# A feed-forward's first turn in another order, and its last kept banks added by transfers

## The chip, the cores and the metric

One core of a Trainium2 chip runs the whole program in one launch. TensorE (PE) multiplies into PSUM, eight banks of 128 x 512 floats; VectorE (DVE), ScalarE (ACT) and GpSimd (POOL) work on SBUF, the first two on PSUM too; SyncE (SP) and GpSimd issue transfers (DMA). The engines run their own queues in the order written and wait for one another by semaphores. The metric is the device time of the launch in microseconds: 1178.3 for the kernel before, the median of 3 runs (1178.07 to 1178.46).

## The reference

Two layers over 256 tokens of width 1024, all float32. Each layer has a feed-forward, a mixer, a cross attention and a second feed-forward:

```python
def swiglu(h, w_gate, w_up, w_down):
    return (jax.nn.silu(h @ w_gate) * (h @ w_up)) @ w_down

for layer in range(DEPTH):
    h = rmsnorm(x, norm_w[layer, 0])
    x = x + 0.5 * swiglu(h, ffn_w_gate[layer, 0], ffn_w_up[layer, 0], ffn_w_down[layer, 0])
    ...    # mixer, cross attention
    h = rmsnorm(x, norm_w[layer, 3])
    x = x + 0.5 * swiglu(h, ffn_w_gate[layer, 1], ffn_w_up[layer, 1], ffn_w_down[layer, 1])
```

So there are four feed-forwards, called f = 0 to 3 in the kernel, with a hidden width of 2816. The change touches these alone.

## The kernel before

**Numbers.** Every weight and activation is split in a high part (`w_hi`, made by ScalarE's copy to fp32r) and a low part (`w_lo`, VectorE's subtraction); a product is high x high + high x low + low x high, three matmuls.

**Turns.** The hidden width is cut into 11 blocks of 256. For each block a chunk of gate weights, one of up weights and one of down weights (1 MB each) is loaded by SyncE into a ring of three slots `raw`. A slot is loaded again when VectorE has made the low part of what was in it (`lo_done`). PE's turn j does the gate product of block j, its up product, and then the down product of block j - 1. Meanwhile ScalarE and VectorE bring the gate out of PSUM (`gate_out` L866, `gate_sum` L1522), scale it (L1527), apply SiLU (L873), bring out the up product (L880, L1533), multiply (L1541) and split the result (`hidden` L885, `hidden_lo` L1549), and they split the chunks of the next turn (L898, L1600 or L1630; L758 and L1376 where chunks are named).

**Mixed down products.** Down products of 6 blocks (f = 0) or 9 (f = 1 to 3) are done with 7 block products in place of 8, from sums of the hidden block's quarters (`gu_sums` L1564, their parts `forms` L891 and L1545) and sums of the weights' quarters (`w_sum` L1558, their parts L931 or L961 and L1624 or L1701). Such a product uses 21 matmuls instead of 24. Banks 4, 5 and 7 go on accumulating; banks 0 to 3 hold terms that are taken out after every turn and summed over the turns in SBUF (`kept`, in `xn`): the first time ScalarE copies them there, later it copies them to `copied` (L909, half 0 is banks 0 and 1, half 1 banks 2 and 3) and GpSimd issues a transfer that adds `copied` into `kept` (L2254). The last time VectorE adds them from PSUM (`mixed_out` L1580, in `turn_read`). When all are in, four `kept_sum` (L1588) and four `kept_added` (L1593) bring them into x.

**The end of a feed-forward.** Block 9's down product and block 10's are plain (24 matmuls each). The last one needs the last hidden block's low part (L1549), and for f = 3 PE does only three of the four parts of block 9's product ahead of it.

**What sets the order.** All orders are written out by hand. Each engine's part is a function `ffn` with `turn` functions in it; semaphore counts tie them together, and a wait holds everything behind it on its engine.

Of the kernel before, what the change touches and what calls it, by code (L numbers as in the profile page):

```python
# [33 lines left out]
FJ = DFF // CW  # L34
# [130 lines left out]
def build(nc, d, out):  # L165
# [3 lines left out]
    with ctx:  # L169
# [343 lines left out]

        def kept_added_at(f, i):

            return (sum(Mixed.COUNT[:f]) - 2 * f + i - 1) * 16

        def w_sums_at(f, i):
            return 4 * mixed_no(f, i) + 4
# [7 lines left out]
        def mixed_mm_at(f, i):  # L527
            return mixed_no(f, i) + 3

        def mixed_read_at(f, i):  # L530
            return 2 * mixed_no(f, i) + 8 * f + 16
# [210 lines left out]
        def _(act):  # L742
# [115 lines left out]
            def ffn(layer, which):  # L858
# [9 lines left out]
                def silu(j):  # L868

                    act.wait_ge(gate_scaled, j + (f * FJ + 1))  # L870
                    if not isinstance(j, int) or j + f:
                        act.wait_ge(mult_done, j + f * FJ)
                    nc.scalar.activation(g_act, gate.rearrange("p m c -> p (m c)"), ACT.Silu).then_inc(silu_done, 1)  # L873
# [14 lines left out]
                def forms(i):  # L888

                    act.wait_ge(gu_summed, i * 3 + (gu_sums_at(f, 0) + 3))  # L890
                    nc.scalar.activation(forms_hi, gu_forms, ACT.Copy).then_inc(gu_hi_done, 1)  # L891
# [42 lines left out]
                if f == 0:  # L934
                    gate_out(0, base + 1)
                    hi_upto(base + 3)
                    squares(0, x, lambda t, h: act.wait_ge(x_in[t], 16))
                    up_out(0, base + 2)
                    act.wait_ge(raw_in[0], landed(3))
                    act.wait_ge(chunks_used, 1)  # L940
                    hi_half(3, 0)
                    hi_half(3, 1)
                    row_copy(0, 5)
                    silu(0)
                    act.wait_ge(raw_in[1], landed(4))
                    act.wait_ge(chunks_used, 2)
                    hi_half(4, 0)
                    hidden(1, gu_hi)
                    hi_half(4, 1)
                else:  # L950
                    hi_upto(base + 3)
                    gate_out(0, base + 1)
                    hi_upto(base + 4)
                    up_out(0, base + 2)
                    row_copy(norm_no(layer, 3 * which), 5)
                    silu(0)
                    act.wait_ge(w_summed, w_sums_at(f, 0) + 2)
                    hi_upto(base + 5)
                    forms(0)
                    act.wait_ge(w_summed, w_sums_at(f, 0) + 4)  # L960
                    nc.scalar.activation(Mixed.w_hi, Mixed.w_sums, ACT.Copy).then_inc(w_sums_hi, 1)  # L961
                if f == 0:

                    turn(1)
                    turn(2, lambda c: mem_hi(range(3 * c, min(3 * c + 3, KT))))
                    turn(3, lambda c: c and squares(1, mem_rows, lambda t, h: act.wait_ge(mem_in, 16), tiles=(c - 1,)),
                         mixed=0)
# [4 lines left out]
                turn(first + 2, mixed=2, out=1, added=True)  # L972
                with act.Fori(3, Mixed.COUNT[f]) as i:
                    turn(i + first, mixed=i, out=i - 1, added=True)
                if f == 0:
                    turn(FJ - 2, small_tables)
                else:
                    turn(FJ - 2)
                made[0] = base + FFN_CHUNKS - 1
                gate_out(FJ - 1, base + FFN_CHUNKS - 3)  # L980
                hi_upto(base + FFN_CHUNKS)
# [379 lines left out]
        def _(dve):  # L1361
# [154 lines left out]
            def ffn(layer, which):  # L1516
                f, base = 2 * layer + which, at["ffn", layer, which]

                def gate_sum(j):

                    dve.wait_ge(gate_copied, j + (f * FJ + 1))
                    V.tensor_tensor(gate, gate_lo, ps[:, 0:2, 0:SEQ], ALU.add).then_inc(gate_read, 1)  # L1522
# [46 lines left out]
                    gu_sum(i, 1, gu_forms[:, 5, :], gu_forms[:, 2, :], gu_forms[:, 1, :], ALU.add)  # L1569
                    gu_sum(i, 2, gu_forms[:, 6, :], gu_forms[:, 3, :], gu_forms[:, 5, :], ALU.subtract)  # L1570

                def mixed_out(i, half, count):

                    if half == 0:
                        dve.wait_ge(mixed_mm, mixed_mm_at(f, i) + 1)
                    else:
                        dve.wait_ge(chunks_used, count)
                    dve.wait_ge(kept_added_in[half], kept_added_at(f, i))
                    kept = Mixed.kept[half]
                    V.tensor_tensor(kept, kept, ps[:, 2 * half:2 * half + 2, :], ALU.add).then_inc(mixed_read, 1)  # L1580

                def kept(q):
                    return Mixed.kept[q // 2][:, q % 2, :]

# [38 lines left out]
                    dve.wait_ge(w_sums_hi, i + (w_sums_hi_at(f, 0) + 1))  # L1623
                    V.tensor_tensor(Mixed.w_lo, Mixed.w_sums, Mixed.w_hi.bitcast(F32), ALU.subtract).then_inc(lo_done, 1)  # L1624

                def turn_read(j, i):

                    def split(m):
                        dve.wait_ge(hi_done, (j - 1) * 3 + (m + 1))
                        V.tensor_tensor(w_lo[:, m % RING, :], raw[:, m % RING, :],  # L1630
                                        w_hi[:, m % RING, :].bitcast(F32), ALU.subtract).then_inc(lo_done, 1)

                    gate_sum(j)
                    gate_scale(j)
                    split(base + 2 + RING)
                    up_sum(j)
                    product(j)
                    dve.wait_ge(mixed_read, mixed_read_at(f, i))
                    mixed_out(i, 0, None)
                    split(base + 3 + RING)  # L1640
                    mixed_out(i, 1, j * 3 + (base + 2))
                    hidden_lo(j, gu_hi, gu_lo)
                    split(base + 4 + RING)

                def turn(j, between=lambda c: None):

                    def split(m):
# [19 lines left out]
                if f == 0:  # L1667
                    gate_sum(0)
                    lo_upto(base + 3)
                    up_sum(0)  # L1670
                    lo_half(3, 0)
                else:
                    n, m = base + 4, (base + 4) % RING
                    lo_upto(base + 3)
                    gate_sum(0)
                    dve.wait_ge(raw_in[m], landed(n))
                    w_sum(0, 0, Mixed.w_sums[:, 0, :], slot[:, 2, :], slot[:, 0, :], ALU.add)
                    dve.wait_ge(w_summed, w_sums_at(f, 0) + 1)
                    w_sum(0, 1, slot[:, 0, :], slot[:, 1, :], slot[:, 0, :], ALU.subtract)
                    lo_upto(base + 4)  # L1680
                    up_sum(0)
                    w_sum(0, 2, Mixed.w_sums[:, 1, :], slot[:, 2, :], slot[:, 0, :], ALU.subtract)
                    w_sum(0, 3, Mixed.w_sums[:, 2, :], slot[:, 3, :], Mixed.w_sums[:, 1, :], ALU.subtract)
                dve.wait_ge(row_read, row_no(norm_no(layer, 3 * which)))
                gate_scale(0)
                if f == 0:
                    lo_half(3, 1)
                    product(0)
                    lo_half(4, 0)
                    hidden_lo(0, gu_hi, gu_lo)  # L1690
                    lo_half(4, 1)
                else:
                    product(0)
                    dve.wait_ge(mult_done, f * FJ + 1)
                    gu_sums(0)
                    dve.wait_ge(hi_done, n + 1)
                    V.tensor_tensor(w_lo[:, m, :], raw[:, m, :], w_hi[:, m, :].bitcast(F32),
                                    ALU.subtract).then_inc(down_split, 1)
                    forms_low(0)
                    dve.wait_ge(w_sums_hi, w_sums_hi_at(f, 0) + 1)  # L1700
                    V.tensor_tensor(Mixed.w_lo, Mixed.w_sums, Mixed.w_hi.bitcast(F32), ALU.subtract).then_inc(lo_done, 1)  # L1701
                first = Mixed.TURN[f]
                if f == 0:
                    turn(1)
# [1 line left out]
                    turn_mixed(first, 0)  # L1706
                with dve.Fori(1, Mixed.COUNT[f]) as i:
                    turn_mixed(i + first, i)
                turn_read(FJ - 2, Mixed.COUNT[f] - 1)
                if f == 0:  # L1710
                    small_tables(2)
                made[0] = base + FFN_CHUNKS - 1
                kept_sum(0, 2, 0)
                kept_sum(1, 3, 2)
                gate_sum(FJ - 1)
                gate_scale(FJ - 1)
                kept_sum(2, 2, 1)
                kept_sum(3, 1, 3)
                dve.wait_ge(half_done, HALF_DONE[norm_no(layer, 3 * which)])
                kept_added(0, 1, 0)  # L1720
                lo_upto(base + FFN_CHUNKS)
                if f < 3:
                    kept_added(1, 1, 3)
                up_sum(FJ - 1)
# [440 lines left out]
        def _(pool):  # L2165
# [80 lines left out]

            def ffn(f):

                for i in range(2, Mixed.COUNT[f]):
                    for half in range(2):  # L2250
                        pool.wait_ge(mixed_read, mixed_read_at(f, i - 1) + half + 1)
                        if f or i > 2:
                            pool.wait_ge(kept_added_in[half], kept_added_at(f, i - 1))
                        pool.dma_start(Mixed.kept[half], Mixed.copied[half],  # L2254
                                       accum_op=ALU.add).then_inc(kept_added_in[half], 16)
# [888 lines left out]
```

## Time and profile before

| | |
|---|---|
| median of 3 runs | 1178.3 us |
| the profiled execution | 1176.1 us, span 1174.3 us |
| PE, matmuls | 1164.5 us busy, 99% of the span |
| VectorE | 997.6 us, 85% |
| ScalarE | 759.0 us, 65% |
| GpSimd | 146.8 us, 13% |
| chain that ended last | PE 95%, VectorE 3%, transfers 1%, issue 1% |
| PE's granted clock | 0.998 of 2.4 GHz over the span |

Matmuls are pipelined, so a busy PE is not one at its peak; whether it waits is better read from the starts of its instructions. Times inside the span are microseconds from its start.

### The profile page before, as it was taken

To read this page: it belongs to the slowest core of one execution; us is meant where nothing else is said; L and a number is where in the kernel's file an instruction comes from. 1 tells how busy PE (TensorE), PEld (TensorE's weight loads), DVE (VectorE), ACT (ScalarE), POOL (GpSimd) and SP (SyncE) were. 2 spreads that over 40 slices of the span, in tenths; PEclk is the share of its full clock that TensorE was granted. 3 is DMA by queue.
4 is the path that set the end of the run, shared out by engine and by line. 5 is a ranking of instruction groups with operands and counts; after the bars stand their busy time and mean duration, and the time that the engine had idled before them with its cause. 6 is when DMAs were issued, how large, how long until landed. Compare 5 with 4: busy or idle time off the path is not lost.

```text
span 1174.3 us, 17919 instructions
## 1 busy us (share of the span) xinstructions
PE 1164.5 (99%) x6742; PEld 1018.1 (87%) x6742; DVE 997.6 (85%) x1166; ACT 759.0 (65%) x972; POOL 146.8 (13%) x147
## 2 busy tenths in 40 slices
PE   9999999999999999999999999999999999999997
PEld 8888889889989888888888888889987898888886
DVE  6789997875657699999989999987786576999997
ACT  7677766753557567777567767654676656667763
POOL 1000121420142010111010101010012122011000
PEclk9999999999999999999999999999999999999999
DMA  9968985454344457999755999846633435589991
GB/s 322 333 194 232 276 241 180 150 185 139 139 147 174 143 179 205 262 275 272 237 179 172 266 278 257 257 145 200 215 109 108 160 113 162 194 242 271 269 268 59
DMA packets 171207, 241.05 MB, mean 205 GB/s; under 512 B 15632, under 2 KB 139920, under 8 KB 171024
## 3 DMA queue, kind: packets, MB, share of 16 engines
q1 hardware_dynamic: 163664, 213.30, 55.1%
q0 software_dynamic: 7344, 26.74, 11.9%
q8 instruction: 36, 0.59, 0.2%
q10 hardware_dynamic: 144, 0.26, 0.1%
q14 instruction: 19, 0.16, 0.0%
HBM read 213.02 MB, written 1.05 MB: 182 GB/s over the span
## 4 chain that ended last, share of the span: by engine, by line
PE 95%; DVE 3%; DMA 1%; issue 1%; ACT 0%; POOL 0%; POOLq 0%; DVEq 0%; ACTq 0%
PE ps L2320 28%; PE ps L2327 15%; PE ps L2299 15%; PE ps L2300 14%; PE ps L2301 14%; PE ps L2402 1%; DMA raw<-in_ffn_w_down 1%; DVE w_parts L1376 1%; PE ps L3053 1%; PE ps L2909 1%; PE ps L2589 1%; PE ps L3089 0%; PE ps L3076 0%; DVE hT L1408 0%; PE ps L3014 0%
## 5 line engine op out<-in xcount | busy, mean ns | idle before, releaser
L2320 PE MATMUL ps<-hT,w_parts 128*128 128x512 f32 x1568 | 374.9, 391 | 0.1
L2320 PEld LDWEIGHTS ps<-hT,w_parts 128*128 128x128 f32 x1568 | 290.0, 188 | 58.3 <-issue 0.5
L1376 DVE TENSOR_TENSOR w_parts<-raw,w_parts 128x2048 fp32r<-128x2048 f32 x82 | 189.2, 2317 | 53.6 <-ACT w_parts L758 53.5
L758 ACT ACTIVATE w_parts<-raw 128x2048 fp32r<-128x2048 f32 x85 | 162.3, 1920 | 73.2 <-PE ps L2301 70.2
L2327 PEld LDWEIGHTS ps<-hT,w_parts 128*128 128x128 f32 x1568 | 201.5, 191 | 7.9
L2327 PE MATMUL ps<-hT,w_parts 128*128 128x256 f32 x1568 | 204.1, 283 | 0.0
L898 ACT ACTIVATE w_parts<-raw 128x2048 fp32r<-128x2048 f32 x78 | 148.9, 1909 | 0.7 <-DMA raw<-in_ffn_w_gate 0.5
L1600 DVE TENSOR_TENSOR w_parts<-raw,w_parts 128x2048 fp32r<-128x2048 f32 x60 | 137.0, 2284 | 0.4 <-ACT w_parts L898 0.4
L2254 POOL DMA_DIRECT2D xn<-arena x50 | 43.4, 868 | 498.8 <-ACT arena L909 498.8
L2299 PE MATMUL ps<-w_parts,hT 128*128 128x512 f32 (+1 forms) x240 | 91.0, 379 | 0.0
L2301 PE MATMUL ps<-w_parts,hT 128*128 128x512 f32 (+1 forms) x240 | 90.1, 375 | 0.0
L2300 PE MATMUL ps<-w_parts,hT 128*128 128x512 f32 (+1 forms) x240 | 90.0, 375 | 0.0
L2299 PE MATMUL ps<-w_parts,arena_r 128*128 128x512 f32 x188 | 73.9, 393 | 2.4 <-DVE mixed_parts L1701 1.2
L931 ACT ACTIVATE mixed_parts<-arena 128x1536 fp32r<-128x1536 f32 x30 | 44.8, 1492 | 47.2 <-DVE arena L1558 47.2
L2300 PE MATMUL ps<-w_parts,arena_r 128*128 128x512 f32 x188 | 73.6, 391 | 0.0
L2301 PE MATMUL ps<-w_parts,arena_r 128*128 128x512 f32 x188 | 73.2, 389 | 0.0
L1621 DVE TENSOR_TENSOR w_parts<-raw,w_parts 128x2048 fp32r<-128x2048 f32 x30 | 68.5, 2283 | 0.0
L873 ACT ACTIVATE arena<-arena 128x512 f32<-128x512 f32 x44 | 27.8, 632 | 54.8 <-DVE arena L1527 54.8
L909 ACT ACTIVATE arena<-ps 128x1024 f32<-128x1024 f32 x50 | 51.0, 1019 | 15.0 <-PE ps L2301 14.9
L929 ACT ACTIVATE w_parts<-raw 128x2048 fp32r<-128x2048 f32 x30 | 57.2, 1907 | 0.0
L2299 PEld LDWEIGHTS ps<-w_parts,hT 128*128 128x128 f32 x240 | 45.2, 188 | 8.5 <-DVE hT L1485 0.4
L1624 DVE TENSOR_TENSOR mixed_parts<-arena,mixed_parts 128x1536 fp32r<-128x1536 f32 x30 | 52.5, 1750 | 0.0
(368 smaller groups left out, 2190.8 us busy)
## 6 DMA issues: line engine op xcount, KB each, us to landing
raw<-in_ffn_w_down SPq DMA_DIRECT2D x44, 1024.0 KB, 6.2
raw<-in_ffn_w_gate SPq DMA_DIRECT2D x43, 1024.0 KB, 5.9
raw<-in_ffn_w_up SPq DMA_DIRECT2D x43, 1024.0 KB, 7.8
xn<-arena POOLq DMA_DIRECT2D x50, 512.0 KB, 6.7
raw<-in_xattn_wkv SPq DMA_DIRECT2D x16, 1024.0 KB, 5.3
raw<-in_even_w_in SPq DMA_DIRECT2D x13, 1024.0 KB, 5.0
raw<-in_xattn_wq SPq DMA_DIRECT2D x8, 1024.0 KB, 5.2
raw<-in_xattn_wo SPq DMA_DIRECT2D x8, 1024.0 KB, 5.3
```

Source lines behind the costliest of these rows:

```text
L758: ins = nc.scalar.activation(hi, src, ACT.Copy)
L898: nc.scalar.activation(w_hi[:, m % RING, :], raw[:, m % RING, :], ACT.Copy).then_inc(hi_done, 1)
L929: nc.scalar.activation(w_hi[:, m, :], raw[:, m, :], ACT.Copy).then_inc(hi_done, 1)
L1376: ins = V.tensor_tensor(lo, src, hi.bitcast(F32), ALU.subtract)
L1600: V.tensor_tensor(w_lo[:, m % RING, :], raw[:, m % RING, :], w_hi[:, m % RING, :].bitcast(F32), ALU.subtract).then_inc(lo_done, 1)
L1621: V.tensor_tensor(w_lo[:, m, :], raw[:, m, :], w_hi[:, m, :].bitcast(F32), ALU.subtract).then_inc(down_split, 1)
L1624: V.tensor_tensor(Mixed.w_lo, Mixed.w_sums, Mixed.w_hi.bitcast(F32), ALU.subtract).then_inc(lo_done, 1)
L2299: mm(dst, l_hi, r_hi, start=start, stop=False)
L2300: mm(dst, l_hi, r_lo, start=False, stop=False)
L2301: return mm(dst, l_lo, r_hi, start=False, stop=stop)
L2320: mm(ps[:, bank0 + m, :], cols(w_hi, n, k, CW, m * P, (m + 1) * P), hT[:, k, :, :].rearrange("p a c -> p (a c)"), start=k == 0, stop=False)
L2327: last = mm(ps[:, bank0 + m, SEQ:], cols(w_lo, n, k, CW, m * P, (m + 1) * P), hT[:, k, 0, :], start=False, stop=k == KT - 1)
```

## The change

It has three parts.

1. **First turn of f = 1, 2 and 3.** VectorE splits chunk 3 ahead of the first weight sums and not behind them, scales the gate before the third and fourth weight sums, splits the down chunk before the product, and makes the weight sums' low part before that of the hidden block's forms. ScalarE copies the down chunk before SiLU and the weight sums before the forms.
2. **Last kept banks of every feed-forward.** VectorE's `mixed_out` and `turn_read` are gone; the turn is a plain one on VectorE. ScalarE copies the banks to `copied` as in the turns before, and GpSimd issues one more pair of transfers per feed-forward (58 in all, 50 before).
3. **The four sums.** They stood on both sides of the last gate's sum and scaling. Now all stand behind, after a wait for both transfers; one update of x and the split of the last down chunk come right after the first sum.

The diff's core:

```diff
 (ScalarE, ffn, f > 0)
                     row_copy(norm_no(layer, 3 * which), 5)
-                    silu(0)
                     act.wait_ge(w_summed, w_sums_at(f, 0) + 2)
                     hi_upto(base + 5)
-                    forms(0)
+                    silu(0)
                     act.wait_ge(w_summed, w_sums_at(f, 0) + 4)
                     nc.scalar.activation(Mixed.w_hi, Mixed.w_sums, ACT.Copy).then_inc(w_sums_hi, 1)
+                    forms(0)
...
-                if f == 0:
-                    turn(FJ - 2, small_tables)
-                else:
-                    turn(FJ - 2)
+                turn(FJ - 2, small_tables if f == 0 else lambda c: None, out=Mixed.COUNT[f] - 1, added=True)
 (VectorE, ffn)
...
-                turn_read(FJ - 2, Mixed.COUNT[f] - 1)
+                turn(FJ - 2)
                 if f == 0:
                     small_tables(2)
                 made[0] = base + FFN_CHUNKS - 1
-                kept_sum(0, 2, 0)
-                kept_sum(1, 3, 2)
                 gate_sum(FJ - 1)
                 gate_scale(FJ - 1)
-                kept_sum(2, 2, 1)
-                kept_sum(3, 1, 3)
+                for half in range(2):
+                    dve.wait_ge(kept_added_in[half], kept_added_at(f, Mixed.COUNT[f]))
+                kept_sum(0, 2, 0)
                 dve.wait_ge(half_done, HALF_DONE[norm_no(layer, 3 * which)])
                 kept_added(0, 1, 0)
                 lo_upto(base + FFN_CHUNKS)
+                kept_sum(1, 3, 2)
+                kept_sum(2, 2, 1)
+                kept_sum(3, 1, 3)
                 if f < 3:
                     kept_added(1, 1, 3)
                 up_sum(FJ - 1)
 (GpSimd, ffn)
-                for i in range(2, Mixed.COUNT[f]):
+                for i in range(2, Mixed.COUNT[f] + 1):
```

VectorE in the first turn of f = 1, before: `w_parts<-raw` is a chunk's low part, `arena<-raw` and `raw<-raw` are weight sums, `arena<-arena,ps` the gate or up sum.

```order
L1376 TENSOR_TENSOR w_parts<-raw,w_parts 128x2048
L1522 TENSOR_TENSOR arena<-arena,ps 128x512
L1558 TENSOR_TENSOR arena<-raw 128x512
L1558 TENSOR_TENSOR raw<-raw 128x512
L1376 TENSOR_TENSOR w_parts<-raw,w_parts 128x2048
L1533 TENSOR_TENSOR arena<-arena,ps 128x512
L1558 TENSOR_TENSOR arena<-raw 128x512
L1558 TENSOR_TENSOR arena<-raw,arena 128x512
L1527 TENSOR_TENSOR arena<-arena 128x512
L1541 TENSOR_TENSOR arena<-arena 128x512
L1564 TENSOR_TENSOR arena<-arena 128x2x128
L1564 TENSOR_TENSOR arena<-arena 128x128 x2
```

The same place in the changed kernel:

```order
L1373 TENSOR_TENSOR w_parts<-raw,w_parts 128x2048
L1519 TENSOR_TENSOR arena<-arena,ps 128x512
L1373 TENSOR_TENSOR w_parts<-raw,w_parts 128x2048
L1555 TENSOR_TENSOR arena<-raw 128x512
L1555 TENSOR_TENSOR raw<-raw 128x512
L1530 TENSOR_TENSOR arena<-arena,ps 128x512
L1524 TENSOR_TENSOR arena<-arena 128x512
L1555 TENSOR_TENSOR arena<-raw 128x512
L1555 TENSOR_TENSOR arena<-raw,arena 128x512
L1662 TENSOR_TENSOR w_parts<-raw,w_parts 128x2048
L1538 TENSOR_TENSOR arena<-arena 128x512
L1561 TENSOR_TENSOR arena<-arena 128x2x128
```

The split of chunk 3 (the second `w_parts<-raw,w_parts` here) moved ahead of the first weight sums, the gate's scaling (L1527, now L1524) ahead of the last two, and the down chunk's split (L1697, now L1662) ahead of the product (L1541, now L1538).

VectorE at the end of f = 1, before, from the last gate's sum to the low half of the last hidden block (`xn<-xn` is a kept sum, `x<-xn` an update of x):

```order
L1522 TENSOR_TENSOR arena<-arena,ps 128x512
L1527 TENSOR_TENSOR arena<-arena 128x512
L1588 TENSOR_TENSOR xn<-xn 128x512 x2
L1593 SCALAR_TENSOR_TENSOR x<-xn,half_rstd,x 128x512
L1376 TENSOR_TENSOR w_parts<-raw,w_parts 128x2048
L1593 SCALAR_TENSOR_TENSOR x<-xn,half_rstd,x 128x512
L1533 TENSOR_TENSOR arena<-arena,ps 128x512
L1541 TENSOR_TENSOR arena<-arena 128x512
L1593 SCALAR_TENSOR_TENSOR x<-xn,half_rstd,x 128x512
L1549 TENSOR_TENSOR mixed_parts<-arena,mixed_parts 128x512
```

The changed kernel, from the same gate sum:

```order
L1519 TENSOR_TENSOR arena<-arena,ps 128x512
L1524 TENSOR_TENSOR arena<-arena 128x512
L1575 TENSOR_TENSOR xn<-xn 128x512
L1580 SCALAR_TENSOR_TENSOR x<-xn,half_rstd,x 128x512
L1373 TENSOR_TENSOR w_parts<-raw,w_parts 128x2048
L1575 TENSOR_TENSOR xn<-xn 128x512 x3
L1580 SCALAR_TENSOR_TENSOR x<-xn,half_rstd,x 128x512
L1530 TENSOR_TENSOR arena<-arena,ps 128x512
L1538 TENSOR_TENSOR arena<-arena 128x512
L1580 SCALAR_TENSOR_TENSOR x<-xn,half_rstd,x 128x512
L1546 TENSOR_TENSOR mixed_parts<-arena,mixed_parts 128x512
```

Two sums that stood ahead of this gate sum now stand behind its scaling with the others, and the first of them carries the wait for the transfers.

ScalarE in the turn of block 9 of f = 1, before (`arena<-ps` 128x512 brings out a gate or up product, 128x1024 a half of the kept banks; `arena_r<-arena` is the hidden block's high part):

```order
L866 ACTIVATE arena<-ps 128x512
L898 ACTIVATE w_parts<-raw 128x2048
L873 ACTIVATE arena<-arena 128x512
L880 ACTIVATE arena<-ps 128x512
L898 ACTIVATE w_parts<-raw 128x2048
L885 ACTIVATE arena_r<-arena 128x512
L898 ACTIVATE w_parts<-raw 128x2048
```

The changed kernel:

```order
L866 ACTIVATE arena<-ps 128x512
L898 ACTIVATE w_parts<-raw 128x2048
L873 ACTIVATE arena<-arena 128x512
L880 ACTIVATE arena<-ps 128x512
L909 ACTIVATE arena<-ps 128x1024
L898 ACTIVATE w_parts<-raw 128x2048
L885 ACTIVATE arena_r<-arena 128x512
L909 ACTIVATE arena<-ps 128x1024
L898 ACTIVATE w_parts<-raw 128x2048
```

A bank copy (L909) now stands ahead of the split of the last up chunk, and one behind the hidden block's copy, ahead of the next split.

## Rows read from the trace of the kernel before

**Rows 1.** Timeline of PE: start, duration, line, operation, count, idle time before.
```profile
426.38 3.92 PE L2320 MATMUL ps<-hT,w_parts 128*128 128x512 f32 x16
...
438.79 0.47 PE L2299 MATMUL ps<-w_parts,arena_r 128*128 128x512 f32 x1 [1.02 <-DVE arena L1522]
...
443.65 3.79 PE L2320 MATMUL ps<-hT,w_parts 128*128 128x512 f32 x16
...
554.90 3.79 PE L2320 MATMUL ps<-hT,w_parts 128*128 128x512 f32 x16
...
570.80 3.79 PE L2320 MATMUL ps<-hT,w_parts 128*128 128x512 f32 x16
...
587.37 0.39 PE L2299 MATMUL ps<-w_parts,mixed_parts 128*128 128x512 f32 x1
...
611.64 3.92 PE L2320 MATMUL ps<-hT,w_parts 128*128 128x512 f32 x16
...
628.09 3.80 PE L2320 MATMUL ps<-hT,w_parts 128*128 128x512 f32 x16
...
1000.06 3.92 PE L2320 MATMUL ps<-hT,w_parts 128*128 128x512 f32 x16
...
1017.62 3.81 PE L2320 MATMUL ps<-hT,w_parts 128*128 128x512 f32 x16
```

**Rows 2.** Timeline of VectorE, first turn of f = 1.
```profile
424.33 0.69 DVE L1558 TENSOR_TENSOR arena<-raw 128x512 f32<-128x512 f32 x1 [1.58 <-DMA raw<-in_ffn_w_down]
...
431.17 0.69 DVE L1541 TENSOR_TENSOR arena<-arena 128x512 f32<-128x512 f32 x1 [0.70 <-ACT arena L873]
...
437.86 0.68 DVE L1522 TENSOR_TENSOR arena<-arena,ps 128x512 f32<-128x512 f32 x1
```

**Rows 3.** Timeline of ScalarE, first turn of f = 1.
```profile
421.30 1.92 ACT L758 ACTIVATE w_parts<-raw 128x2048 fp32r<-128x2048 f32 x1
...
427.11 1.28 ACT L873 ACT_TABLE_LOAD   x1
```

**Rows 4.** Timeline of VectorE, end of f = 1.
```profile
578.50 1.41 DVE L1588 TENSOR_TENSOR xn<-xn 128x512 f32<-128x512 f32 x2
...
580.49 2.29 DVE L1376 TENSOR_TENSOR w_parts<-raw,w_parts 128x2048 fp32r<-128x2048 f32 x1
...
583.36 0.69 DVE L1533 TENSOR_TENSOR arena<-arena,ps 128x512 f32<-128x512 f32 x1
...
585.52 0.69 DVE L1549 TENSOR_TENSOR mixed_parts<-arena,mixed_parts 128x512 fp32r<-128x512 f32 x1
```

**Rows 5.** Timeline of ScalarE, last two turns of f = 1.
```profile
556.04 1.01 ACT L909 ACTIVATE arena<-ps 128x1024 f32<-128x1024 f32 x1
...
571.00 0.63 ACT L885 ACTIVATE arena_r<-arena 128x512 fp32r<-128x512 f32 x1 [2.38 <-PE ps L2301]
```

**Rows 6.** GpSimd's and SyncE's issues; landings of these two, then of all 50.
```profile
557.35 0.87 POOL L2254 DMA_DIRECT2D xn<-arena  x1 [3.37 <-ACT arena L909]
...
557.71 0.37 SPq L689 DMA_DIRECT2D raw<-in_ffn_w_up  x1
...
DMA to landing us min/median/max: 6.9/6.9/6.9
...
1031.72 0.89 POOL L2254 DMA_DIRECT2D xn<-arena  x1 [33.08 <-ACT arena L909]
...
1031.74 0.37 SPq L689 DMA_DIRECT2D raw<-in_ffn_w_gate  x1
...
DMA to landing us min/median/max: 8.9/8.9/8.9
...
DMA to landing us min/median/max: 5.2/6.7/9.1
```

**Rows 7.** PE's last matmul; a window with mean granted clock before the DMA share.
```profile
1167.59 0.28 PE L2301 MATMUL ps<-w_parts,mixed_parts 128*128 128x256 f32 x1
...
1170.00:1170.50 0.50, 0.00 (x0) 0.00 (x0) 0.50 (x2) 0.50 (x1) 0.00 (x0) 0.90 0.99 377
```

More of the change, by code:

```diff
@@ L514, in kept_added_at @@
         def kept_added_at(f, i):
-            return (sum(Mixed.COUNT[:f]) - 2 * f + i - 1) * 16
+            return (sum(Mixed.COUNT[:f]) - f + i - 1) * 16
         def w_sums_at(f, i):
@@ L1570, in gu_sums @@
                     gu_sum(i, 2, gu_forms[:, 6, :], gu_forms[:, 3, :], gu_forms[:, 5, :], ALU.subtract)
[L1572 to L1580, printed above, removed]
                 def kept(q):
@@ L1624, in turn_mixed @@
                     V.tensor_tensor(Mixed.w_lo, Mixed.w_sums, Mixed.w_hi.bitcast(F32), ALU.subtract).then_inc(lo_done, 1)
[L1626 to L1643, printed above, removed]
                 def turn(j, between=lambda c: None):
@@ L1675, in ffn @@
                     gate_sum(0)
+                    lo_upto(base + 4)
                     dve.wait_ge(raw_in[m], landed(n))
@@ L1679, in ffn @@
                     w_sum(0, 1, slot[:, 0, :], slot[:, 1, :], slot[:, 0, :], ALU.subtract)
-                    lo_upto(base + 4)
                     up_sum(0)
-                    w_sum(0, 2, Mixed.w_sums[:, 1, :], slot[:, 2, :], slot[:, 0, :], ALU.subtract)
-                    w_sum(0, 3, Mixed.w_sums[:, 2, :], slot[:, 3, :], Mixed.w_sums[:, 1, :], ALU.subtract)
                 dve.wait_ge(row_read, row_no(norm_no(layer, 3 * which)))
@@ L1692, in ffn @@
                 else:
+                    w_sum(0, 2, Mixed.w_sums[:, 1, :], slot[:, 2, :], slot[:, 0, :], ALU.subtract)
+                    w_sum(0, 3, Mixed.w_sums[:, 2, :], slot[:, 3, :], Mixed.w_sums[:, 1, :], ALU.subtract)
+                    dve.wait_ge(hi_done, n + 1)
+                    V.tensor_tensor(w_lo[:, m, :], raw[:, m, :], w_hi[:, m, :].bitcast(F32),
+                                    ALU.subtract).then_inc(down_split, 1)
                     product(0)
@@ L1695, in ffn @@
                     gu_sums(0)
[L1696 to L1699, printed above, removed]
                     dve.wait_ge(w_sums_hi, w_sums_hi_at(f, 0) + 1)
                     V.tensor_tensor(Mixed.w_lo, Mixed.w_sums, Mixed.w_hi.bitcast(F32), ALU.subtract).then_inc(lo_done, 1)
+                    forms_low(0)
                 first = Mixed.TURN[f]
```

## The prediction

> **What bounds the kernel now.** I read the page first: the matrix engine (PE) is busy almost the whole span, so a change elsewhere can only take away or add gaps on PE. Then I read PE's timeline for gaps. A turn of a feed-forward is 15.90 us from one gate product to the next (554.90 to 570.80), of which the last 4.8 are the mixed down product; that is the pace with no gap [rows 1]. The first turns of the three later feed-forwards are longer: 426.38 to 443.65 is 17.27, 611.64 to 628.09 is 16.45, 1000.06 to 1017.62 is 17.56. About 0.1 of each is the slower restart after the small row products (3.92 against 3.79 for 16 matmuls), so 1.26 + 0.44 + 1.55 = 3.25 us are lost there. What is waited for stands in the second row: PE resumes at 438.79 after VectorE's gate sum L1522, which starts at 437.86 [rows 1, 2]. The first feed-forward has no such turn. Last I read what VectorE, ScalarE, the transfers and PE do between the last mixed product (it ends at 570.80 in the second feed-forward) and the final down product at 587.37: 16.57 us of gate, up and down products without a gap [rows 1, 4].
>
> **Part 1, the first turn in the other order (three feed-forwards).** VectorE runs the same 15 operations up to the gate sum of hidden block 1. What goes is idle time: 1.58 us in which it stood before the first weight sum until a load landed, and 0.70 before the product until ScalarE's SiLU was done [rows 2]. The split of chunk 3 now fills the first gap. It needs ScalarE's copy (421.30 + 1.92 = 423.22) while VectorE is free at 422.7, so about 0.5 of new idle remains [rows 3]. Net 1.58 + 0.70 - 0.5 = 1.8 us earlier: the gate sum starts near 436.1, and PE, which followed its start by 0.9 (437.86 to 438.79), could go on at 437.0. It is free at 437.8 (438.79 less the 1.02 it stood) [rows 1, 2]. That leaves 0.8 of slack where there was a wait. On ScalarE the copy of the next chunk (1.9) and then the table load (1.28, which ran in idle time at 427.11 and now stands behind that copy) come ahead of SiLU [rows 3]. SiLU then ends at about 427.1 + 1.9 + 1.3 + 0.6 = 430.9, and VectorE by then has two weight sums and a split of 2.3 to do, until 431.7; nothing waits. Behind it, the weight sums' high part is copied before the forms, so both are ready when VectorE asks. Gain: the whole 3.25. Its bounds are 0 (something else comes as late) and 3.5 (a little of the lag reaches the second turn too).
>
> **Part 2, the last kept banks by ScalarE and a transfer (all four feed-forwards).** Removed from VectorE: two additions out of PSUM. They lay in the last turn but one, where VectorE gets ahead of PE; what comes behind them is bound by PE's products, so removing them gains nothing. Added on ScalarE: two copies of 1.0 us, in a stretch where it stood idle for 2.38 us before 571.00 and longer behind it [rows 5]. PE needs the first two banks at 570.80; the copy, at the place it has in the loop turns, ends near 568.7. So these cost nothing. The cost is in the transfer. Half 1 can be copied when PE's mixed product is over: ScalarE's hidden copy at 571.00, the bank copy behind it, its end near 572.55, and GpSimd issues 0.3 later, as in the loop (556.04 + 1.01 to 557.35): 572.85, that is 2.05 behind the end of the mixed product [rows 5, 6].
>
> **Part 3, the sums behind the last gate and a wait for that transfer.** In VectorE's queue behind the new wait stand: four sums, three of the updates of x, the split of the last down chunk, the up sum, the product and the low half of the hidden block. PE's final product waits for the last of these. From the first sum to the up sum it took 4.86 us (578.50 to 583.36, in it the 2.29 of the split); two more sums now stand inside, 0.61 each without a dependence between neighbours: 6.0. From the up sum to the low half it is 2.2 (583.36 to 585.52), and from the start of such an operation to PE's start 0.9 (437.86 to 438.79). So PE starts 9.1 us after the wait ends [rows 1, 2, 4]. With landing time L, counted from issue, the stall per stage end is 2.05 + L + 9.1 - 16.57 = L - 5.4. If the transfer is never late, VectorE starts where it is done with the gate, 578.50 or 7.70 after the mixed product, and the stall is 7.70 + 9.1 - 16.57 = 0.2.
>
> So everything hangs on L. Over 50 transfers it was 5.2 to 9.1, median 6.7 [rows 6]. It follows the weight load issued beside it. With the load 0.36 us behind the transfer (557.71 against 557.35) L was 6.9; with 0.02 behind (1031.74 against 1031.72) it was 8.9 [rows 6]. In the last turn the load that comes next waits for VectorE's split of the last up chunk. That waits for ScalarE's copy, which now stands behind the bank copy of half 0. From the first two banks of the mixed product (about 567.5): bank copy to 568.6, chunk copy (1.9) to 570.5, split (2.3) to 572.8, load issued at 572.87. That is a tie with the transfer at 572.85, hence the row of the tie and not the median: I take 8.6, with 7.4 to 9.1 as what a shift of some tenths does. Stall 3.2 each for feed-forwards two and three. In the first, two small table copies on ScalarE push the bank copy some 0.3 back, which the load does not share; the longer way and the shorter L cancel, 3.2 again. In the last feed-forward no load follows, L is near its low end of 5.2, PE comes a quarter product (1.4) earlier and one update fewer (0.7) stands in the way: 2.05 + 5.2 + 8.4 - 15.2 = 0.45; I take 0.4, as PE stands a little there already.
>
> **Sum.** -3.25 + 3 x 3.2 + 0.4 = +6.75 us. The profiled execution took 1176.1 (span 1174.3), 2.2 less than the median of the runs, 1178.3. I add the sum to the median: 1185.0.
>
> **Rivals.** (a) *The transfer behaves as in the loop:* the load slips behind it by 0.4 or more, L is 5.7 to 6.9. For it: half 1 had such values in most loop turns. Against it: there VectorE was late with the split and so held the load back. At 6.5 the stalls are 3 x 1.1 + 0.7 = 4.0, net +0.75: 1179.0 (1176.7 to 1180.3 for the two ends). A gain and a loss that cancel.
> (b) *Not slower: the transfer is hidden altogether.* Place: VectorE's wait ahead of the first sum. It decides below L = 5.6, where the landing falls before 578.50. Then the stalls are 3 x 0.2 + 0.4 = 1.0, net -2.25: 1176.0. Only the lowest of the 50 landings are this short [rows 6].
> By the Trainium skill, "DMA: Bandwidth & Descriptors", section "Anatomy of one DMA — SWDGE (gpsimd) path", a transfer issued there takes 2.0 us plus its bytes over 436 thousand a microsecond, by estimate 3.2 us for these 512 KB, and by that rule (b) would hold. The trace has 5.2 at the least, so I side with the rows.
> (c) *The clock.* After PE's last matmul (1167.59 + 0.28) the granted clock fell from its upper level, 2.4 GHz, to 1.2 GHz: the half microsecond from 1170.00 has a mean of 0.90, so it fell near 1170.4, 2.5 us after the end [rows 7]. A stall of 3.2 is longer than that; the stalls of before, about 1 us, are not. No row shows PE working at the lower level after a stall. If it stays as long as it took to fall, half of 2.5 is lost per fall; for three of them, 3.8 more: 1188.8.
> (d) *The first turn doesn't get faster,* because ScalarE's new order puts the table load or the forms in the way; with part 2 as forecast: 1178.3 + 10.0 = 1188.3. Against it: the 0.8 us of slack worked out above.
>
> **Chances.** Forecast 0.47 (its own range 1181.5 to 1187, from L of 7.4 to 9.1), (a) 0.23, (b) 0.07, (c) 0.18, (d) 0.05. Two runs of this kernel can be told apart from about 0.2%, 2.4 us. Faster by more than that: part of (b) and the edge of (a), 0.06. Within: most of (a), the rest of (b), 0.21. Slower: 0.73. The range leaves out (b) and the upper part of (c): 1177.5 to 1189.5.
>
> **What would show it.** Right: in the first turns PE goes from up to mixed product without a gap, and from gate to gate they take 16.0; VectorE shows idle time behind the last gate's scaling until a transfer into the kept banks lands, some 3 us in feed-forwards one to three and next to none in the last; PE stands about 3 us before the final down product of these three, and ScalarE's hidden copy there is late. The landing of the last half-1 transfer should be near 8.6, its weight load issued within 0.1 us of it. Wrong: landings under 7 there, a gap left in the first turns, or a granted clock of 0.5 behind the stalls.

## The result

The changed kernel takes 1188.93 us, the median of 4 runs (1185.85 to 1192.59); the kernel before took 1178.18 beside it (4 runs, 1177.03 to 1178.46). The ratio is 1.0098, with a 95% interval of 1.0078 to 1.0117: 10.75 us slower where the forecast was 6.75. The slower side was right, the size too small: 1188.93 lies at the upper end of the range (the ratio on the 1178.3 that the forecast started from gives 1189.8, just above it), and near the time of rival (c), the clock, which had a chance of 0.18.

| | before | after |
|---|---|---|
| profiled execution | 1176.1, span 1174.3 | 1192.59, span 1190.8 |
| PE's granted clock, mean | 0.998 | 0.991 |
| turn from the first gate product of f = 1 to the next | 17.27 | 16.02 |
| PE's wait ahead of the final down product, f = 0, 1, 2, 3 | none of 0.25 or more | 4.40, 3.33, 3.29, 0.61 |

**The first turns.** PE's timeline of the changed kernel (start, duration, engine, line, operation; in square brackets how long the engine stood idle before and what released it), the first turn of f = 1, which answers to [rows 1]:

```profile
433.87 3.92 PE L2290 MATMUL ps<-hT,w_parts 128*128 128x512 f32 x16
...
449.89 0.39 PE L2290 MATMUL ps<-hT,w_parts 128*128 128x512 f32 x1
```

From gate to gate it is 449.89 - 433.87 = 16.02, and no row in between has a bracket; the wait of 1.02 at 438.79 of [rows 1] is gone. The last first turn, 1017.40 to 1033.42, is 16.02 as well.

**The end of f = 1.** The two transfers' issues beside the loads (GpSimd's and SyncE's timelines), VectorE's and PE's timelines, then the answer on the second transfer alone:

```profile
579.02 0.38 SPq L662 DMA_DIRECT2D raw<-in_xattn_wkv  x1
...
579.08 0.87 POOL L2224 DMA_DIRECT2D xn<-arena  x1 [3.05 <-ACT arena L909]
...
584.13 0.69 DVE L1524 TENSOR_TENSOR arena<-arena 128x512 f32<-128x512 f32 x1
588.17 0.69 DVE L1575 TENSOR_TENSOR xn<-xn 128x512 f32<-128x512 f32 x1 [3.34 <-DMA xn<-arena]
...
596.27 0.69 DVE L1546 TENSOR_TENSOR mixed_parts<-arena,mixed_parts 128x512 fp32r<-128x512 f32 x1
...
593.39 0.39 PE L2271 MATMUL ps<-w_parts,arena_r 128*128 128x512 f32 x1
597.11 0.76 PE L2269 MATMUL ps<-w_parts,mixed_parts 128*128 128x512 f32 x1 [3.33 <-DVE mixed_parts L1546]
597.67 0.63 PE L2270 MATMUL ps<-w_parts,mixed_parts 128*128 128x512 f32 x1
598.10 0.63 PE L2271 MATMUL ps<-w_parts,mixed_parts 128*128 128x512 f32 x1
...
604.76 0.39 PE L2269 MATMUL ps<-w_parts,mixed_parts 128*128 128x512 f32 x1
604.99 0.39 PE L2270 MATMUL ps<-w_parts,mixed_parts 128*128 128x512 f32 x1
...
605.45 1.80 PE L2372 MATMUL ps<-consts,x 128*128 128x128 f32 x15
```
```profile
L2224 POOL DMA_DIRECT2D xn<-arena x1: 870/870/870, 579.1 to 579.1; - x1
...
DMA to landing us min/median/max: 9.0/9.0/9.0
```

Read it from the top. The weight load goes out 0.06 us ahead of the transfer; the transfer lands 9.0 us after its issue; VectorE is done with the gate at 584.8 and stands until 588.17; PE's product starts 8.94 after that and has stood 3.33. Then comes what the forecast left out: the matmuls follow at 0.43 us each (597.67 to 598.10), and only near the end at 0.23 (604.76 to 604.99). The final product takes 605.45 - 597.11 = 8.34; at f = 0 and 2, counted the same way, 7.85 and 7.08.

The view by stretches shows the granted clock (fourth figure) ahead of the final products, in the stalls and in the products, for f = 0, 1 and 2:

```profile
core 0: us, PE busy (x), PEclk, DMA share, GB/s
176.00:180.70 4.70, 4.70 (x22) 1.00 0.26 90
180.70:185.20 4.50, 0.10 (x1) 0.78 0.74 235
185.20:193.10 7.90, 7.90 (x25) 0.69 0.43 131
588.00:593.60 5.60, 5.60 (x27) 1.00 0.45 140
593.60:597.10 3.50, 0.18 (x1) 0.87 0.80 277
597.10:605.40 8.30, 8.29 (x24) 0.64 0.40 127
778.00:784.00 6.00, 6.00 (x30) 1.00 0.49 158
784.00:787.50 3.50, 0.20 (x2) 0.98 0.75 259
787.50:794.50 7.00, 7.00 (x24) 0.77 0.37 102
```

A mean between 0.5 and 1 is a stretch partly at 1.2 GHz. The clock falls during each stall, and the product behind it pays.

### The profile page after: what moved, and what is told of

Same layout as the page of the kernel before. It is cut to its first block and busy times, and to the rows that moved or that the text cites. A ratio compares the mean times of both kernels' runs of the same rounds, so it can differ in the third digit from the quotient of the medians.

```text
span 1190.8 us, 17935 instructions
## 1 busy us (share of the span) xinstructions
PE 1170.9 (98%) x6742; PEld 1022.7 (86%) x6742; DVE 989.4 (83%) x1158; ACT 768.0 (64%) x980; POOL 152.5 (13%) x155
## 5 line engine op out<-in xcount | busy, mean ns | idle before, releaser
L1373 DVE TENSOR_TENSOR w_parts<-raw,w_parts 128x2048 fp32r<-128x2048 f32 x82 | 189.2, 2317 | 54.5 <-ACT w_parts L758 54.5
L1587 DVE TENSOR_TENSOR w_parts<-raw,w_parts 128x2048 fp32r<-128x2048 f32 x60 | 137.1, 2284 | 0.4 <-ACT w_parts L898 0.4
L2224 POOL DMA_DIRECT2D xn<-arena x58 | 50.3, 867 | 549.4 <-ACT arena L909 549.4
L909 ACT ACTIVATE arena<-ps 128x1024 f32<-128x1024 f32 x58 | 59.1, 1019 | 24.2 <-PE ps L2271 24.2
L1608 DVE TENSOR_TENSOR w_parts<-raw,w_parts 128x2048 fp32r<-128x2048 f32 x30 | 68.5, 2284 | 0.0
L1617 DVE TENSOR_TENSOR w_parts<-raw,w_parts 128x2048 fp32r<-128x2048 f32 x18 | 41.2, 2290 | 15.5 <-ACT w_parts L898 15.5
```

The source lines that it names most:

```text
L909: nc.scalar.activation((Mixed.copied if added else Mixed.kept)[half], ps[:, 2 * half:2 * half + 2, :], ACT.Copy).then_inc(mixed_read, 1)
L1373: ins = V.tensor_tensor(lo, src, hi.bitcast(F32), ALU.subtract)
L1587: V.tensor_tensor(w_lo[:, m % RING, :], raw[:, m % RING, :], w_hi[:, m % RING, :].bitcast(F32), ALU.subtract).then_inc(lo_done, 1)
```

## The experiments

Theory A, formed from the trace: the change is the sum of three things, a gain in the first turns, stalls at the stage ends that come from a transfer slowed by the load issued with it, and the fall of the clock in these stalls. The rivals stand with each run. Each run was timed beside the kernel before, in two groups; its median was 1177.62 (17 runs) in the first and 1177.38 (29 runs, those included) at the end.

### The first turns alone

The kernel before with the hunks of part 1 only:

```diff
-                    silu(0)
                     act.wait_ge(w_summed, w_sums_at(f, 0) + 2)
                     hi_upto(base + 5)
-                    forms(0)
+                    silu(0)
...
+                    forms(0)
 (and VectorE's first turn as in the changed kernel)
```

> The kernel before with only the new order of the first turns (VectorE and ScalarE); the stage ends stay as they were. Theory A (the first turns give what the trace of the changed kernel shows, 17.27, 16.45 and 17.56 down to 16.0, and nothing takes it back): 3.3 to 3.5 us faster, 1174.8. Rival (the time won there is waited out at the next place, so the whole +10.75 belongs to the stage ends): 1178.2, within 0.2%.

1172.63 us (5 runs, 1172.21 to 1174.82), ratio 0.9965 (0.9952 to 0.9978): 4.1 us faster by the ratio, within 2.6 and 5.7; between the medians it is 5.0. PE's first turn of f = 1:

```profile
426.59 3.92 PE L2320 MATMUL ps<-hT,w_parts 128*128 128x512 f32 x16
...
442.61 2.66 PE L2320 MATMUL ps<-hT,w_parts 128*128 128x512 f32 x11
```

Again 16.02. Nothing takes the gain back, so the rival falls. This kernel is faster than both others.

### The stage ends alone

The changed kernel with the first turn's hunks taken back (the reverse of the diff above).

> The changed kernel with the old order of the first turns; only the last kept banks' transfers and the late sums remain. Theory A (the two halves of the change add up, and the ends cost 10.75 + 3.4): 1192.3, first turns again 17.3, 16.5 and 17.6. Rival (the first turns gave nothing): 1188.9, as the changed kernel.

1193.33 us (4 runs, 1191.24 to 1195.97), ratio 1.0144 (1.0129 to 1.0159): 17 us slower by the ratio, 15.7 between the medians. The first turns take 17.14, 17.61 and 17.47; the second is 1.1 longer than expected. With the first turns' ratio, 1.0144 x 0.9965 = 1.0109 against the 1.0098 of the whole change (1.0078 to 1.0117): the two parts add up.

### The stall filled with matmuls

```diff
+                if f < 3:
+                    pe.wait_ge(gate_read, (f + 1) * FJ)
+                    for _ in range(12 if f else 16):
+                        mm(ps[:, 0, :], hT[:, 0, 0, 0:P], hT[:, 0, :, :].rearrange("p a c -> p (a c)"),
+                           start=True, stop=True)
                 n = base + FFN_CHUNKS - 1
                 pe.wait_ge(lo_done, n + 1)
```

> The changed kernel; in the stalls ahead of the final product of feed-forwards one to three PE runs 12 (16 in the first) matmuls of 512 columns, some 0.24 us each, into banks that nobody reads, so that it is not idle for more than about 1 us; the final product still starts as late. Theory A (stall and clock are two separate costs): the granted clock stays at its upper level there, the final products take 5.4 instead of 7.1 to 8.3 us, some 6.9 us less in a profiled execution that would otherwise be like the changed kernel's 1192.6, so about 1186, and the runs lie closer together; the stalls alone are 12.0, so 1178.2 - 3.4 + 12.0 = 1186.8. Rival (the long final products have another cause, the loads and transfers beside them): final products stay at 7 to 8 us, time 1188.9 or, if the fillers run late, more.

1184.98 us (5 runs, 1184.04 to 1185.57), ratio 1.0063 (1.005 to 1.0076). PE at the end of f = 1, and the stretches of the fillers and of the final products of f = 0, 1 and 2:

```profile
591.09 2.88 PE L2546 MATMUL ps<-hT 128*128 128x512 f32 x12
594.39 0.47 PE L2269 MATMUL ps<-w_parts,mixed_parts 128*128 128x512 f32 x1 [0.42 <-DVE mixed_parts L1546]
...
599.96 1.25 PE L2372 MATMUL ps<-consts,x 128*128 128x128 f32 x10
```
```profile
180.40:185.00 4.60, 3.34 (x16) 1.00 0.73 230
185.00:190.60 5.60, 5.60 (x25) 1.00 0.19 42
590.70:594.40 3.70, 3.28 (x16) 1.00 0.76 259
594.40:600.10 5.70, 5.70 (x26) 1.00 0.20 48
778.00:781.80 3.80, 3.38 (x15) 1.00 0.77 246
781.80:787.50 5.70, 5.66 (x25) 1.00 0.21 40
```

The final product takes 599.96 - 594.39 = 5.57 (8.34 without the fillers), the clock stays at 1.00, and VectorE waits as long as ever (3.15 us at 585.45). The runs lie within 1.5 us instead of 6.7. So the clock's part is a cost of its own: in the profiled executions 1192.59 - 1185.57 = 7.0, between the medians 1188.93 - 1184.98 = 4.0 (by the ratios 1.0098 - 1.0063, 4.1). The rival, slow products from the traffic beside them, falls: in the first 5.5 us of these products the DMA share is 0.13 to 0.18 in the changed kernel, 0.18 to 0.19 with the fillers, and 0.31 to 0.37 in the kernel before, where the product takes 5.45.

### The next load behind the transfer's landing

```diff
             def named_chunks(first, last, f):
                 for n in range(first, last):
+                    if n == first:
+                        sp.wait_ge(kept_added_in[1], kept_added_at(f, Mixed.COUNT[f]))
```

> The changed kernel; at the ends of feed-forwards one to three SyncE issues the next weight load only when the last transfer of half 1 has landed. Theory A (the transfer is slow because the 1 MB load is issued in a tie with it): issue to landing falls from 9.0 to 9.8 to about 5, VectorE's wait from 3.3 to 4.4 us to under 0.5, PE's stall with it, no clock fall; 3.4 saved in the first turns less about 1.1 for what is left: 1175.9, up to 2 more if the load, now some 5 us later, is itself waited for. Rival (the transfer takes 9 us at this place by itself, behind the first half's and beside VectorE and ScalarE): waits stay at 3.3 us, 1188.9 or above.

1175.15 us (12 runs, 1173.96 to 1179.77), ratio 0.9987 (0.9975 to 0.9998). One wait on SyncE brings 13.8 us back between the medians, 13.1 by the ratios. The end of f = 1: GpSimd and SyncE, the landing, VectorE, PE.

```profile
575.75 0.87 POOL L2226 DMA_DIRECT2D xn<-arena  x1 [3.05 <-ACT arena L911]
...
580.40 0.38 SPq L664 DMA_DIRECT2D raw<-in_xattn_wkv  x1
```
```profile
DMA to landing us min/median/max: 4.6/4.6/4.6
```
```profile
580.80 0.69 DVE L1526 TENSOR_TENSOR arena<-arena 128x512 f32<-128x512 f32 x1
581.41 0.69 DVE L1577 TENSOR_TENSOR xn<-xn 128x512 f32<-128x512 f32 x1
...
590.35 0.47 PE L2271 MATMUL ps<-w_parts,mixed_parts 128*128 128x512 f32 x1
```

4.6 instead of 9.0, the landing lies ahead of the gate's scaling, and neither VectorE nor PE waits. The end of f = 0 didn't follow: there the transfer still took 7.7 us with no load issued beside it, VectorE waited 2.25 for it and PE stood 2.59. (This execution took 1178.09, 2.9 above the median.)

### The next load behind the first half's landing

The same wait, on `kept_added_in[0]`.

> The changed kernel; at the ends of feed-forwards one to three the next weight load waits only for the landing of the last transfer of half 0, so that it is issued some microseconds behind the transfer of half 1 and before that one lands. Theory A (only a load issued in a tie or ahead takes the queues first): half 1 lands 5 to 7 us after issue, VectorE's wait is 0 to 1.5 us, time 1175 to 1179. Rival (any load beside the transfer makes it late): landing stays near 9, 1185 or above.

1175.5 us (10 runs, 1174.28 to 1179.17), ratio 0.9982 (0.9969 to 0.9994): as the run before. The load of f = 1 goes out 2.13 us behind the transfer, which now lands 5.0 us after issue:

```profile
572.90 0.87 POOL L2226 DMA_DIRECT2D xn<-arena  x1 [3.05 <-ACT arena L911]
...
575.03 0.38 SPq L664 DMA_DIRECT2D raw<-in_xattn_wkv  x1
```
```profile
DMA to landing us min/median/max: 5.0/5.0/5.0
```

So it is the load issued together with the transfer that delays it, not any load that comes before it lands. At f = 2 the load goes out 1.21 behind, and the transfer takes 5.9.

This run also shows what is left at f = 0. The first half (GpSimd at 161.62) took 8.2 us; the last down chunk's load goes out ahead of it, at 160.81. The first halves in the other runs fit that reading: with this load 0.53 us ahead they took 9.4 and 9.6, with 0.8 to 0.9 ahead 8.2, with 1.1 to 1.3 ahead 7.2 to 8.3, and with 2.13 ahead, at f = 1, 6.0 to 6.3. The second half, issued at 165.79, took 6.5, so that it landed at 172.3, 2.5 behind the first; in the run before it was the same (9.4 and 7.7, 2.5 apart). That fits a second half held up by a late first one, but no run tests it alone.

Against the first turns alone 2.5 and 2.9 us remain between the medians of these two runs. In the trace of this one, 2.85 longer, 2.36 have a row: PE's waits at f = 0 (1.11) and in the last feed-forward (0.60), and 0.65 more between PE's last matmul and the end of the span (7.08 against 6.43).

### The sums last

```diff
                 gate_scale(FJ - 1)
+                lo_upto(base + FFN_CHUNKS)
+                up_sum(FJ - 1)
+                product(FJ - 1)
+                hidden_lo(FJ - 1, gu_hi_last, gu_lo_last)
                 for half in range(2):
                     dve.wait_ge(kept_added_in[half], kept_added_at(f, Mixed.COUNT[f]))
 (then the four sums and the four updates)
```

> The changed kernel with VectorE's two waits for the last transfers, the four sums and the updates of x moved behind everything that PE's final product needs (split of the last down chunk, up sum, product, low half of the hidden block). The transfers land as late as before, 9 us after issue. Theory A (it is VectorE's queue behind the wait that costs): the final product starts without a gap as in the kernel before and the clock stays up; the sums and updates, some 6 us, then run from the landing (17 us behind the mixed product) on, beside the final product of 5.4 us, and end near 23 us behind it where the product ends near 22, so up to 1.5 us of new wait at three stage ends: 1172.6 to 1177. Rival (PE is late because of ScalarE's added copies or the moved splits, not because of the wait): PE still stands 3 us there, 1185 or more.

1181.09 us (12 runs, 1180.15 to 1184.62), ratio 1.0035 (1.0023 to 1.0047). PE's final products start without a wait, although the load goes out with the transfer (573.09 against 573.16 at f = 1): it was VectorE's queue behind its wait. But 8.5 us are lost against the first turns alone, where 4.4 at most were expected. The next run says where.

### Both cures

The sums last and the load behind the landing.

> Both cures at once: sums and updates behind the low half of the hidden block, and the next weight load issued when the last transfer has landed. Theory A: the transfer lands before VectorE asks for it, nothing waits, and what is left of the change is the first turns' gain: 1172.6, as the kernel with the first turns alone, or up to 2 more for the later load. Rival (the late sums or the later load cost by themselves): 1175 or more.

1180.6 us (12 runs, 1180.16 to 1183.18), ratio 1.0027 (1.0015 to 1.0039): as with the sums last alone; no wait for a transfer shows in either, and still the expected 1172.6 to 1174.6 is missed; the rival holds. VectorE and PE at the end of f = 1 in this kernel:

```profile
586.04 1.41 DVE L1577 TENSOR_TENSOR xn<-xn 128x512 f32<-128x512 f32 x2
...
591.35 2.29 DVE L1375 TENSOR_TENSOR w_parts<-raw,w_parts 128x2048 fp32r<-128x2048 f32 x1
593.55 2.72 DVE L1501 SCALAR_TENSOR_TENSOR x<-ps,half_rstd,x 128x512 f32<-128x512 f32 x4
...
594.35 2.63 PE L2372 MATMUL ps<-consts,x 128*128 128x128 f32 x16 [0.85 <-DVE x L1501]
```

and the same two operations with the first turns alone, where the sums lie ahead:

```profile
588.57 1.43 DVE L1502 SCALAR_TENSOR_TENSOR x<-ps,half_rstd,x 128x512 f32<-128x512 f32 x2
...
591.78 1.91 PE L2402 MATMUL ps<-consts,x 128*128 128x128 f32 x16
```

The sums, the updates and a chunk's split keep VectorE until 593.55, so the final product's own additions to x, which otherwise start at 588.57 beside that product, come behind it, and PE waits with turning x for the next stage. The wait of 0.85 stands at all three stage ends (186.60, 594.35, 780.09); over these PE falls 4.7 us behind the first turns alone. The other 3.2 us lie behind PE's last matmul, where neither expectation had a term. In the last feed-forward the sums and updates also come ahead of the final product's additions, first with the first turns alone, then here:

```profile
1158.98 0.75 DVE L1502 SCALAR_TENSOR_TENSOR x<-ps,half_rstd,x 128x512 f32<-128x512 f32 x1 [0.56 <-PE ps L2301]
```
```profile
1166.85 0.75 DVE L1501 SCALAR_TENSOR_TENSOR x<-ps,half_rstd,x 128x512 f32<-128x512 f32 x1
```

They start 5.4 before PE's last matmul ends (1164.40) there, and 2.2 before it (1169.08) here, and the span ends 6.43 and 9.64 behind it. The run with the sums last alone shows the same 0.85 three times and 9.65.

## Why the prediction was right and wrong

| term | forecast | traces | runs |
|---|---|---|---|
| first turns | -3.25 | -3.2 | -5.0 (1172.63 - 1177.62); -4.1 by the ratio |
| stalls at the ends | +10.0 | +11.6 (4.40 + 3.33 + 3.29 + 0.61) | +12.4 (1184.98 - 1172.63) |
| clock | 0 | +6.6 (7.85 + 8.34 + 7.08 less 3 x 5.57) | +4.0 (1188.93 - 1184.98) |
| sum | +6.75 | +15.0 of 16.5 | +11.3; 10.75 beside its own runs of the kernel before |

The runs' column adds up by construction, since each term starts where the one above it ends; that gain and loss add up is shown by the run with the stage ends alone. Of the 1.5 us that the traces' column lacks, 0.66 lie behind PE's last matmul (1183.70 to 1190.78, before 1167.87 to 1174.29), and 0.36 come from products of 5.57 where the kernel before has 5.45.

- **Part 1: right.** The turns are 16.0 as forecast, without a gap. With the first turns alone the gate sum starts at 436.18, forecast 436.1. (d) falls.
- **Part 2, ScalarE's copies at nothing: right** as far as the runs go: the transfer goes out 2.04 behind the mixed product (577.04 to 579.08), forecast 2.05, and with the load held back f = 1 ends without any wait.
- **Part 3's chain: right, and closely.** "PE starts 9.1 us after the wait ends" came out at 8.94. The stall L - 5.4 gives 3.6 for an L of 9.0; PE's wait is 3.33. With an L of 4.6 there is none, as the formula says.
- **The landing time: mis-sized.** The step "L = 8.6" and the claim for f = 0, where "the longer way and the shorter L cancel". The load goes out not 0.02 behind the transfer, as in the row of the tie [rows 6], but 0.06 ahead at f = 1 and 2 and 0.30 ahead at f = 0, and L is 9.0, 9.0 and 9.8. At f = 1 and 2 that changed little (stalls of 3.33 and 3.29 for 3.2). At f = 0 the transfer came later by the 0.3 that was forecast, but the L that was to be shorter is the longest, and the stall 4.40 for 3.2. Over all ends the trace has 11.6 for 10.0.
- **The last feed-forward: the size right, by another way.** 0.61 against 0.4. With no load behind it the transfer landed in 4.5, at 1167.13, and VectorE, done with the gate at 1168.27, doesn't wait for it. The 0.61 is the queue behind the gate, 8.28 from the first sum to PE's start (forecast 8.4), with no part of L in it.
- **The clock: the step that failed.** It was left at zero in the sum, and as rival (c) priced at 1.25 a fall with a chance of 0.18. The fall of [rows 7] came 2.5 us after PE's last matmul, and the forecast's own stalls were 3.2. By these two numbers (c) deserved more than a side case, though a stall of 3.18 without a fall is on record too (last section); "no row shows PE working at the lower level after a stall" was true because the longest stall of before was 1.20. A fall cost 1.5 to 2.8 us in the profiled execution, the slowest of the four, not 1.25, and that is the term that the sum lacked, 4.0 us between the medians: PE goes on at 1.2 GHz behind the stall, for some (1 - 0.64) x 2 x 8.3 = 6.0 us of the product at f = 1 and 3.2 at f = 2.
- **(a) and (b) fall:** the landings were not those of the loop, and not hidden. By the Trainium skill, "DMA: Bandwidth & Descriptors", section "Anatomy of one DMA — SWDGE (gpsimd) path", the transfer would take an estimated 3.2 us. The shortest here is 4.5, without a load beside it, and the measurement decides.

The Trainium skill, "DMA: Bandwidth & Descriptors", section "Queues, rings and completion order", says that a DMA engine takes turns, packet by packet, between the queues that have work for it. For a transfer that takes 4.6 alone, an even share would make some 9 of it beside a load that starts with it, by estimate; 9.0 was measured, so the traces agree there. For loads 0.36, 1.21 and 2.13 us later the same estimate gives 8.8, 8.0 and 7.1, and the traces have 6.9, 5.9 and 5.0: there the measurement decides. Why it is some 2 us less each time, no run here shows.

## What to carry to other kernels

Before an operation is put behind a wait, add up everything that its engine does between that wait and what the busiest engine needs: here 9 us stood behind one semaphore. A transfer that must land soon shouldn't be issued together with a large one that has time; holding the large one back cost one wait on SyncE and gave 13.8 us. A stall of PE of some 3 us is to be priced twice, once for the wait and once for the slow matmuls behind it: of the six stalls of 3.13 to 4.40 in the changed kernel and the one with the stage ends alone, five brought a fall of the clock. And an operation moved out of the way of one stage can stand in the way of the next: no kernel here that adds the last banks by transfers is as fast as the first turns alone, 1172.63.

## What was not expected of the hardware

The clock doesn't fall after every such stall. With the stage ends alone, PE waited 3.18 us at the end of f = 0, 3.13 at f = 1 and 3.38 at f = 2; the stretches of the stall and the product, for f = 0, 1 and 2:

```profile
178.00:183.20 5.20, 2.03 (x9) 1.00 0.66 208
183.20:188.90 5.70, 5.69 (x26) 1.00 0.20 45
590.60:593.70 3.10, 0.00 (x0) 1.00 0.78 272
593.70:601.00 7.30, 7.28 (x26) 0.77 0.35 113
781.00:784.50 3.50, 0.19 (x1) 1.00 0.82 270
784.50:791.90 7.40, 7.33 (x26) 0.77 0.40 111
```

No fall at f = 0, and one at f = 1 behind a slightly shorter wait, which came only when PE was at work again. So the length of a stall alone doesn't decide. That falls come and go also fits the spread of the changed kernel: its four runs have mean clocks of 0.991, 0.994, 0.995 and 0.997 for 1192.59, 1190.28, 1187.58 and 1185.85 us, the lower the slower, and the filled kernel 0.998 to 0.999 for all of its runs. What decides whether a given stall brings a fall, these runs don't settle.
